# Low parts of the feed-forward weight tiles: made by a GpSimd subtraction instead of a ScalarE copy and an adding transfer

### What does this kernel compute?

```python
def swiglu_ffn(x, g, w_gate, w_up, w_down):
    h = rms_norm_2(x, g)
    return (jax.nn.silu(h @ w_gate) * (h @ w_up)) @ w_down
...
    x = x + 0.5 * swiglu_ffn(x, ffn1_norm[l], ffn1_w_gate[l], ffn1_w_up[l], ffn1_w_down[l])
...
    x = x + 0.5 * swiglu_ffn(x, ffn2_norm[l], ffn2_w_gate[l], ffn2_w_up[l], ffn2_w_down[l])
```

### What does the change do?

For the 136 tiles of the feed-forwards GpSimd computes the low part as raw minus high, in one instruction, and counts it in new semaphores, `lo_made`. ScalarE makes only the high part of these tiles and signals after it. The waits of SyncE's queue and of TensorE for a low part are for `lo_made` there, and for `lo_landed` of the transfer at all other tiles. In the diff, context lines are kept and further places where TensorE's waits are renamed in the same manner are left out.

```diff
 LAST = 14
 JOINED = {TILES0[stage] + FFN_NO[m, half]: JOINS * f + m - PLAIN
           for f, stage in enumerate(FFNS) for m in range(PLAIN, FF) for half in range(2)}
+SUBTRACTED = frozenset(n for stage in FFNS for n in range(TILES0[stage], TILES0[stage] + TILES[stage]))
+LOW_COUNT = []
+for _n in range(sum(TILES)):
+    _same = [m for m in range(_n % RING, _n + 1, RING) if (m in SUBTRACTED) == (_n in SUBTRACTED)]
+    LOW_COUNT.append(len(_same) * (1 if _n in SUBTRACTED else 16))
 BARRIERS = ()
 PAIR_CLEARED = 1
 PI = 3.1415925
...
         def join_tile(f, m):
             return TILES0[FFNS[f]] + FFN_NO[m, 0]
 
+        def low_ready(n):
+
+            return (lo_made if n in SUBTRACTED else lo_landed)[n % RING], LOW_COUNT[n]
+
         def part_of(m):
             return max(PLAIN, SPANS[m // KC][0]), SPANS[m // KC][1]
...
             n_tiles = sum(TILES)
             for n in range(RING, n_tiles):
 
-                sp.wait_ge(lo_landed[n % RING], 16 * (n // RING))
+                sp.wait_ge(*low_ready(n - RING))
                 if n - RING in JOINED:
                     sp.wait_ge(w_summed, JOINED[n - RING] + 1)
                 sp.dma_start(w_raw[:, n % RING, :], weights[n % N_TILES]).then_inc(landed[n % RING], 16)
...
                 u = n % RING
                 pool.wait_ge(hi_done, n + 1)
                 width = QUARTER if n in JOINED and n - 1 in JOINED and JOINED[n - 1] == JOINED[n] else D
+                if n in SUBTRACTED:
+                    pool.tensor_tensor(w_lo[:, u, 0:width].bitcast(F32R), w_raw[:, u, 0:width],
+                                       w_hi[:, u, 0:width].bitcast(F32), ALU.subtract).then_inc(lo_made[u], 1)
+                    return
                 pool.dma_start(w_lo[:, u, 0:width], w_raw[:, u, 0:width], accum_op=ALU.add).then_inc(lo_landed[u], 16)
 
             pool.dma_start(con[:, P:NCONST], consts_in[:, P:NCONST]).then_inc(con_loaded, 16)
...
                 act.wait_ge(landed[s], k.up(landed[s], 16))
                 if n >= RING:
                     act.wait_ge(tile_done, k.at("prep", 1 - RING))
-                return copy(w_hi[:, s, :], w_raw[:, s, :])
+                instr = copy(w_hi[:, s, :], w_raw[:, s, :])
+                return instr.then_inc(hi_done, 1) if n in SUBTRACTED else instr
 
             def prep_low():
 
                 s = k.n.get("prep", 0) % RING
-                act.activation(w_lo[:, s, :].bitcast(F32R), w_raw[:, s, :], ACT.Copy, scale=-1.0).then_inc(hi_done, 1)
+                if k.n["prep"] not in SUBTRACTED:
+                    act.activation(w_lo[:, s, :].bitcast(F32R), w_raw[:, s, :], ACT.Copy, scale=-1.0).then_inc(hi_done, 1)
                 k.up("prep")
 
             def prep():
...
                 u = n % RING
                 act.wait_ge(landed[u], k.up(landed[u], 16))
                 act.wait_ge(tile_done, n + 1 - RING)
-                copy(w_hi[:, u, 0:QUARTER], w_raw[:, u, 0:QUARTER])
-                act.activation(w_lo[:, u, 0:QUARTER].bitcast(F32R), w_raw[:, u, 0:QUARTER], ACT.Copy, scale=-1.0)\
-                    .then_inc(hi_done, 1)
+                copy(w_hi[:, u, 0:QUARTER], w_raw[:, u, 0:QUARTER]).then_inc(hi_done, 1)
                 k.up("prep")
 
             def ffn(f, last_adds):
...
             def tile(groups, arriving=None, room=None, between=None):
 
                 s = k.n.get("tile", 0) % RING
+                pe.wait_ge(*low_ready(k.n["tile"]))
                 k.up("tile")
-                pe.wait_ge(lo_landed[s], k.up(lo_landed[s], 16))
                 for bank, first, last, blocks in groups:
                     if room is not None and bank in room:
                         pe.wait_ge(read_out, room[bank])
```

More of the change, by code:

```diff
@@ L274, in build @@
         lo_landed = [sem(f"lo_landed{i}") for i in range(RING)]
+        lo_made = [sem(f"lo_made{i}") for i in range(RING)]
         tile_done = sem("tile_done")
@@ L2154, in two_tiles @@
                 slots = [(k.n["tile"] + n) % RING for n in range(2)]
+                ready = [low_ready(k.n["tile"] + n) for n in range(2)]
                 k.up("tile", 2)
-                ready = [k.up(lo_landed[s], 16) for s in slots]
                 for which, b in order:
                     if b == 0:
-                        pe.wait_ge(lo_landed[slots[which]], ready[which])
+                        pe.wait_ge(*ready[which])
                     pe.wait_ge(split_lo, arriving[b])
@@ L2173, in first_tiles @@
                 k.up("tile", 2)
-                for s in range(2):
-                    k.up(lo_landed[s], 16)
                 for n in range(KC + late):
@@ L2264, in joined @@
                     first, second = k.n["tile"] % RING, (k.n["tile"] + 1) % RING
+                    first_low, second_low = low_ready(k.n["tile"]), low_ready(k.n["tile"] + 1)
                     k.up("tile", 2)
-                    first_lo, second_lo = k.up(lo_landed[first], 16), k.up(lo_landed[second], 16)
                     def tile_quarter(u, n):
@@ L2281, in bank_read @@
                             pe.wait_ge(read_out, READ0[stage] + PLAIN - (n < 2))
-                    pe.wait_ge(lo_landed[second], second_lo)
+                    pe.wait_ge(*second_low)
                     x_operand(0)
@@ L2288, in joined @@
                     product(m, *tile_quarter(second, 0), 0, 0, True).then_inc(product_done, 1)
-                    pe.wait_ge(lo_landed[first], first_lo)
+                    pe.wait_ge(*first_low)
                     x_operand(1)
@@ L2563, in _ @@
             for n in range(2):
-                s = (k.n["tile"] + n) % RING
-                pe.wait_ge(lo_landed[s], k.n[lo_landed[s]] + 16)
+                pe.wait_ge(*low_ready(k.n["tile"] + n))
             first_projection(0, range(3))
@@ L2590, in _ @@
             for _ in range(2):
-                k.up(lo_landed[k.n["tile"] % RING], 16)
                 k.up("tile")
```

### Where does the old version spend its time?

How to read it: one execution, slowest core, us unless ns; L and a number is a source line. 1 busy time by engine, 2 the same in 40 slices (tenths; PEclk the granted TensorE clock), 3 DMA queues, 4 the chain that set the end, 5 groups by cost and what they waited for, 6 DMA issues and landing times.

```text
span 1775.0 us, 26517 instructions
## 1 busy us (share of the span) xinstructions
PE 1743.1 (98%) x10204; PEld 1441.1 (81%) x10204; DVE 1117.8 (63%) x1918; ACT 1169.3 (66%) x1719; POOL 381.6 (21%) x457
## 2 busy tenths in 40 slices
PE   9997999999999999999999999999999999999999
PEld 7875787778787887989989776767777879899897
DVE  6998567756747677637446466696754467275372
ACT  6788768666666776747647775666575667476473
POOL 2787012332322111111111111100101111111111
PEclk9999999999999999999999999999999999999999
DMA  8898678666565787787887976545656877878877
GB/s 248 190 213 183 168 195 217 158 168 156 134 154 127 189 192 181 175 195 183 190 183 187 261 175 144 126 114 131 153 131 170 202 190 174 202 172 194 190 176 182
DMA packets 91693, 313.88 MB, mean 177 GB/s; under 512 B 12144, under 2 KB 12272, under 8 KB 90800
## 3 DMA queue, kind: packets, MB, share of 16 engines
q0 software_dynamic: 45488, 145.26, 43.2%
q1 hardware_dynamic: 43488, 156.00, 27.9%
q10 hardware_dynamic: 2592, 10.94, 1.7%
HBM read 160.88 MB, written 6.29 MB: 94 GB/s over the span
## 4 chain that ended last, share of the span: by engine, by line
PE 80%; DVE 9%; ACT 6%; DMA 4%; issue 1%; POOL 1%; ACTq 0%; DVEq 0%; POOLq 0%
PE ps L2147 48%; PE ps L2257 19%; PE ps L2164 3%; DMA w_lo<-w_raw 3%; PE ps L2222 2%; DVE ps L1693 2%; ACT w_hi L632 1%; ACT w_lo L646 1%; PE ps L2475 1%; PE ps L2487 1%; PE ps L2730 1%; PE ps L2691 1%; PE ps L2516 1%; PE ps L2775 1%; PE ps L2788 1%
## 5 line engine op out<-in xcount | busy, mean ns | idle before, releaser
L551 POOL DMA_DIRECT2D w_lo<-w_raw x289 | 247.7, 859 | 1317.0 <-ACT w_lo L646 1233.8
L632 ACT ACTIVATE w_hi<-w_raw 128x1024 fp32r<-128x1024 f32 (+1 forms) x289 | 288.6, 999 | 140.9 <-PE ps L2147 124.2
L2147 PE MATMUL ps<-H_hi,w_hi 128*128 128x512 f32 x680 | 277.9, 409 | 10.0 <-DMA w_lo<-w_raw 8.6
L2147 PE MATMUL ps<-H_lo,w_hi 128*128 128x512 f32 x680 | 265.0, 390 | 0.0
L2147 PE MATMUL ps<-H_hi,w_lo 128*128 128x512 f32 x680 | 264.9, 390 | 0.0
L646 ACT ACTIVATE w_lo<-w_raw 128x1024 fp32r<-128x1024 f32 x253 | 264.8, 1046 | 0.0
L2147 PEld LDWEIGHTS ps<-H_hi,w_hi 128*128 128x128 f32 x680 | 127.7, 188 | 47.2 <-issue 13.4
L1383 DVE SCALAR_TENSOR_TENSOR X<-ps,X 128x512 f32<-128x512 f32 (+1 forms) x68 | 49.2, 723 | 174.8 <-PE ps L2147 166.9
L2147 PEld LDWEIGHTS ps<-H_lo,w_hi 128*128 128x128 f32 x680 | 127.8, 188 | 31.3 <-issue 6.5
L2147 PEld LDWEIGHTS ps<-H_hi,w_lo 128*128 128x128 f32 x680 | 127.6, 188 | 27.1
L2147 PE MATMUL ps<-mid_hi,w_hi 128*128 128x512 f32 x352 | 137.3, 390 | 1.5 <-DVE mid_lo L1390 1.5
(11 more groups left out here) (423 smaller groups left out, 4079.2 us busy)
## 6 DMA issues: line engine op xcount, KB each, us to landing
w_raw<-weights SPq DMA_DIRECT2D x289, 512.0 KB, 4.3
w_lo<-w_raw POOLq DMA_DIRECT2D x253, 512.0 KB, 5.4
w_lo<-w_raw POOLq DMA_DIRECT2D x36, 256.0 KB, 4.7
pl_P<-spill ACTq DMA_DIRECT2D x1, 2048.0 KB, 9.6
spill<-X ACTq DMA_DIRECT2D x8, 256.0 KB, 5.8
X<-spill ACTq DMA_DIRECT2D x2, 1024.0 KB, 5.9
out<-X SPq DMA_DIRECT2D x8, 256.0 KB, 3.7
at_pair<-at_raw POOLq DMA_DIRECT2D x96, 16.0 KB, 2.3
```

The source lines that it names most:

```text
L551: pool.dma_start(w_lo[:, u, 0:width], w_raw[:, u, 0:width], accum_op=ALU.add).then_inc(lo_landed[u], 16)
L632: return act.activation(out_ap, in_ap, ACT.Copy)
L2147: mm = pe.matmul(ps[:, bank, :], w, x, start=first and n == 0 and q == 0, stop=last and n == len(blocks) - 1 and q == 2, skip_group_check= ...
```

### How fast was the old version?

| | us |
|---|---|
| time, median of 3 runs (lowest to highest) | 1777.87 (1776.98 to 1780.1) |
| profiled execution: its own time / span | 1776.79 / 1775.0 |
| busy in the span: TensorE, its weight loads | 1743.1, 1441.1 |
| busy in the span: VectorE, ScalarE, GpSimd | 1117.8, 1169.3, 381.6 |
| TensorE's waits, 662 to 1045 us (first feed-forward) | 2.2 for a low part's transfer, 1.0 for var, 0.7 for mid_lo, 0.7 for H_lo |
| granted TensorE clock | 0.997 of full speed |

### Faster or slower?

The edit cost 2.0% of the run time.

The changed kernel takes 1809.95 us (median of four runs, 1808.85 to 1813.63), against 1777.42 us for the kernel before in the same comparison: the ratio is 1.0195, with a 95% interval of 1.0181 to 1.021. It is slower by 32.5 us. The profiled execution took 1808.85 us, its span is 1807.0 us.

What follows compares the result with a forecast made beforehand. TensorE was taken to bound the two feed-forwards; its three waits, 2 x (2.2 + 1.05 + 0.7) = 7.9 us, should go, 7 were kept: 1777.9 - 7 = 1770.9 us, range 1767.8 to 1775.5 us.

Steps and rivals of the forecast that it cites:

- the gain that was forecast: Both feed-forwards: 7 us kept of 7.9 us of TensorE waits, as a next chain may lie close behind.
- What bounds the feed-forwards, and what could be won: Both feed-forwards: TensorE bounds them; its three waits (2.2, 1.05, 0.7 us) should all go, twice, 7.9 us.
- The length of a subtraction: Feed-forward tiles: GpSimd subtracts 128x1024 in an estimated 2.6 us, about 6 us less than the adding transfer.
- That a subtraction costs nothing but its own time: Feed-forward tiles: the 1770.9 us forecast has no term for GpSimd's subtractions slowing VectorE; that stands only as the slower case.
- The way to slower: Joined pairs: subtractions stretch VectorE's sums and low parts, 0.4 us stall in each of 36, 14 us, about 1785; slower 0.08.

### Why was the prediction wrong?

**The main cause.** While GpSimd subtracts, VectorE's operations with both operands in SBUF stand still, and VectorE's chain then holds TensorE up. With everything of the change kept, but GpSimd filling the low parts with zeros for 1.91 us a tile instead of reading two operands for 2.40 us, the kernel took 1767.8 us and VectorE was busy 1117.9 us, as before the change; with the subtractions it takes 1810 us and VectorE is busy 1260.1 us. The kernel before with needless GpSimd subtractions added, whose result nobody waits for, takes 1815.4 us. So the loss goes when the reads go, and comes when such subtractions are all that is added. Between the kernel with the fills and the changed one lie 42 us: the gain that was forecast was there, and the reads cost more than four times as much.

**What bounds the feed-forwards, and what could be won: right.** The prediction counted three waits of TensorE in each feed-forward, for the adding transfer (2.2 us), for var (1.0 to 1.1 us) and for the low part of the middle activations (0.7 us), and kept 7 of these 7.9 us. With GpSimd filling instead of reading all three are gone and one of 0.6 us for another copy has come, so 2 x (3.95 - 0.6) = 6.7 us; that kernel's span is 6.6 us shorter, its median 9.2 us. In the changed kernel itself the third wait stayed (1.0 us).

**The length of a subtraction: right.** It was estimated at 2.6 us from 1.3 us for half as many elements; alone it takes 2.4 us.

**That a subtraction costs nothing but its own time: wrong, and this step failed.** The sum entered at zero what GpSimd's work does to the others. The one row of GpSimd arithmetic that it read was that of the convolution's additions (1.3 us in the median, 1.85 us at most), but most of VectorE's operations that run beside those in that stage have one operand in PSUM, as `ps<-cv_a,par,ps` and `tmp<-ps,cv_acc` (0.69 us there). In the feed-forwards much of VectorE's work is SBUF with SBUF: the quarter sums, their low parts, the operands of the joined products. Of these, a sum of 128x512 went from 0.68 to 1.60 us in the mean, while `tmp<-ps,rx`, with an operand in PSUM, stayed at 0.42 us, although all 36 of these began while a subtraction ran. The Trainium skill says just this (SBUF — State Buffer, "Who interferes with whom"): a VectorE instruction with two SBUF inputs contends with a GpSimd instruction that reads SBUF, not with one that only writes it. The same page of the Trainium skill adds ("Summary: rules for kernel authors") that the one to issue second is blocked fully until the first is done. The traces agree: VectorE's low part of 128x512 that began 0.16 us into a subtraction ended 0.55 us behind it, and beside the zero fills none of these low parts took over 687 ns.

**The way to slower: the mechanism was named, its size and its place were off.** The prediction gave 0.4 us of stall in each of 36 joined pairs, 14 us, and a chance of 0.08 for slower. In the pairs TensorE does wait, 16 times for rs, a copy by ScalarE of one of a pair's products (8.0 us, at most 0.6 us at a time). But the larger loss lies at the head of the pairs. At the start of each feed-forward VectorE has to normalise eight chunks, make seven operands with their low parts and prepare two pairs' sums, one thing behind the other, and ScalarE's preparation of the next tile waits in turn behind copies of VectorE's results. The subtractions for the tiles that are prepared there fall into that chain: normalising four chunks (x_first) took 4.88 us instead of 2.74, two low parts of operands (B_lo) 5.34 instead of 2.36, the last two operands made from the halves (x_second and x_first) 3.3 us each instead of 1.22. So TensorE reached the third product of the first joined pair 8.9 us before its operand's low part (H_lo) was there, in both feed-forwards.

**What was not counted at all: the clock behind a long wait.** After 8.9 us without work TensorE's granted clock was 0.50 over its next 4.43 busy us and 0.87 over 4.00 us more: (1 - 0.50) x 4.43 + (1 - 0.87) x 4.00 = 2.7 us lost. In the second feed-forward it was 0.50 over 2.69 busy us and 0.55 over 1.00 us more, 1.8 us lost, so some 4.5 us for both. TensorE's busy time grew by 7.5 us in all (1743.1 to 1750.6 us); the rest of that is not assigned. Summed over the span, TensorE's new and longer waits (17.8 for H_lo, 8.0 for rs, 2.9 for low parts from GpSimd, 2.8 for r, and 0.4 more for mid_lo) less those that went or shrank (5.9 for transfers, 2.1 for var) are 23.9 us; with the 7.5 us of busy time that makes 31.4 of the span's 32.0 us.

**Where it lies.** With the first 12 tiles of each feed-forward put back on the copy and the transfer, the kernel took 1791.2 us, without a wait for H_lo there and with the full clock from 712 to 722 us: 18.4 of the 32.5 us go with 24 of the 136 tiles, 14.1 us with the other 112. A wait of 2.8 us stands a little later in that kernel, and the granted clock is 0.50 behind it too (730 to 732 us).

### What carries over to other kernels?

Before elementwise work is moved to GpSimd, list what VectorE does at that time and where its operands lie: where both are in SBUF, up to the moved work's whole time is to be entered in VectorE's chain, and where one is in PSUM, none of it was seen there. An engine that is 63% busy on average can still be the only one in the chain at the start of a stage; size a rival there first, and add the clock that TensorE loses behind a long wait. A gain counted from TensorE's waits can be sound while the means of getting it costs more than it.

### What was not expected of the hardware?

GpSimd and VectorE shut each other out for whole instructions, in both directions: two subtractions of 2.4 us took 6.49 us with one of VectorE's operations running ahead of the first and another between them, and the longest single one took 3.6 us. The moment decides whom it hits: needless reads added to the kernel before behind the transfers' issues, so later than the subtractions, left the low part that fills w_lo at 0.68 us in the mean and stretched the sums to 1.85 us, at a like total (1815 us against 1810). And GpSimd's writes did not disturb VectorE here: with 272 fills in place of the 136 subtractions, VectorE's busy time was within 0.1 us of that of the kernel before.
